# Decays, up projections and gates of a hybrid attention block placed at other points of the program

### Which function is being tuned?

```python
proj = h @ w_in[l]
hq, hf, hi, hg, cq, ckv, kidx, widx = jnp.split(proj, IN_SPLITS, axis=-1)
# mixer A, gated recurrence: 4 heads, state 128x128, chunks of 64
f = lb + (1.0 - lb) * sigmoid(hf); kf = 1.0 - f; b = cumsum(log(f))      # the decays
q_dec = silu(hq) * exp(b); k_inv = kf * exp(-b)
scores = where(causal, q_dec @ k_inv.T, 0); o_intra = scores @ hi
d_state = (kf * exp(b_last - b)).T @ hi
state = exp(b_last) * state + d_state                                    # over 8 chunks
o_a = rms_norm(o_intra + q_dec @ state, norm_g) * silu(hg)               # the gates
# mixer B: an indexer keeps 128 keys per query, then 8 heads of 64
q = rms_norm(cq) @ w_q_up; k, v = split(rms_norm(ckv) @ w_kv_up)         # the up projections
idx_score = sum_i w_i * relu(q_idx_i @ k_idx.T); sel = top_k(idx_score, 128)
o_b = softmax(q @ k[sel].T * scale - slopes * dist) @ v[sel]
h = layer_norm(ALPHA * h + concat(o_a, o_b) @ w_out, ln1)
h = layer_norm(ALPHA * h + moe_ffn(h), ln2)      # 64 experts, 8 per token, 1 shared
```

### What was edited?

Four things move, and one scratch buffer with them. (1) VectorE computes the decays of heads 0 to 2 ahead of tile 1's selection, and head 3's after it, followed by the normalisation of the kv latent (`normed_kv`). (2) ScalarE's order of logarithms, exponentials, relus, queries and inputs is rewritten to fit. (3) The twelve up projections (qu, ku, vu) leave the place after tile 1's logits and are issued just before and in steps 0 to 3 of attention. (4) All eight gate units (hg0 to hg7) are projected in the recurrence, two per head, each with its own Silu; the joint Silu over 128x1024 is gone. Steps of the output projection, the transposes and the residual are renumbered, and the reload of x is split in two. The states' buffer lies elsewhere, so that the kv weights stay in place longer.

```diff
-        states = at(46336, 2, NCH, DV)
+        states = at(18432, 2, NCH, DV)
 # order of the PSUM units
         logits(1)
-        for m in range(4):
-            unit(f"qu{m}", "up_a", m + 1)
-        for m in range(4):
-            unit(f"ku{m}", "up_a", 4 + m + 1)
-        for t in range(NT):
-            unit(f"vu{t}", "up_a", 8 + t + 1)
...
-                unit(f"hg0{h}", "gate_a", h + 1)
+                unit(f"hg{2 * h}", "gate_a", 2 * h + 1)
                 unit(f"dsa{h}", "st_v", 7 * h + 7)
                 unit(f"dsb{h}", "st_v", 7 * h + 6)
+                unit(f"hg{2 * h + 1}", "gate_a", 2 * h + 2)
...
-        GATE_AT = (0, 1, 2, 3)
-        MIXT_AT = (4, 5, 6, 7)
-        OUT_STEP = {8: (0, 0), 9: (0, 1), 11: (1, 0), 12: (1, 1), 15: (2, 0), 16: (2, 1)}
+        MIXT_AT = (3, 4, 5, 6)
+        OUT_STEP = {7: (0, 0), 9: (0, 1), 11: (1, 0), 13: (1, 1), 15: (2, 0), 16: (2, 1)}
+        UPS_AT = {-1: ("qu0", "ku0"), 0: ("qu1", "ku1", "vu0"), 1: ("qu2", "ku2", "vu1"), 2: ("qu3", "ku3", "vu2"),
+                  3: ("vu3",)}
 # DMA queue
+            sp.wait_ge(S["o_a"], HG)
+            sp.dma_start(acc[:, 0:2], x_tiles[:, 0:2]).then_inc(S["ld_xr"], 16)
             sp.wait_ge(S["oT_a"], HG)
-            sp.dma_start(acc, x2.rearrange("(t p) d -> p t d", p=P)).then_inc(S["ld_xr"], 16)
+            sp.dma_start(acc[:, 2:NT], x_tiles[:, 2:NT]).then_inc(S["ld_xr2"], 16)
 # ScalarE (before: sigmoids 1-3, qidx, relus(1), the 12 up copies, Ln of 4 heads, Exps of 4 heads,
 #  relus(2), queries, relus(3), inputs)
+            forget(1)
+            forget(2)
+            index_queries(0)
+            for h in range(HG - 1):
+                forget_log(h)
+            forget(HG - 1)
+            index_queries(1)
+            for i in range(IH):
+                relu(1, i)
+            for h in range(HG - 1):
+                decay(h)
+            queries(0)
+            queries(1)
+            forget_log(HG - 1)
+            for i in range(IH):
+                relu(2, i)
+            decay(HG - 1)
+            queries(2)
+            queries(3)
+            relu(3, 0)
+            relu(3, 1)
+            inputs_of(0)
+            relu(3, 2)
+            relu(3, 3)
+            inputs_of(1)
...
-                if g in GATE_AT:
-                    n = GATE_AT.index(g)
-                    act.wait_ge(S["units"], made(f"hg1{n}"))
-                    copy(gate[:, n, 256:512], bank(f"hg1{n}")[:, 0:256]).then_inc(S["gr_a"], 1)
-                    if n == NT - 1:
-                        act.wait_ge(S["gr_a"], NT)
-                        a.activation(gate[:, :, 256:512], gate[:, :, 256:512], ACT.Silu).then_inc(S["gate_a"], 1)
 # VectorE
-            dve.wait_ge(S["sqrt_a"], 3)
-            link(v.reciprocal(rt[:, 0], rt[:, 0]))
-            v.scalar_tensor_tensor(ckT, ckT, gkv[:, 0:1], rt[:, 0], ALU.mult, ALU.mult).then_inc(S["norm_v"], 1)
+            def normed_kv():
+                dve.wait_ge(S["sqrt_a"], 3)
+                link(v.reciprocal(sqk, sqk))
+                v.scalar_tensor_tensor(ckT, ckT, gkv[:, 0:1], sqk, ALU.mult, ALU.mult).then_inc(S["norm_v"], 1)
...
+            decays(range(HG - 1))
             for t in range(1, NT):
                 n = (t + 1) * P
                 if t == 2:
-                    decays()
+                    decays([HG - 1])
+                    normed_kv()
...
-                dve.wait_ge(S["gate_p"], NT if h < 2 else 2 * NT)
+                dve.wait_ge(S["gate_p"], 2 * NT)
...
-            MIXER_STEP = {2: 0, 3: 1, 5: 2, 6: 3}
-            RES_STEP = {9: (0, 0), 10: (0, 1), 12: (1, 0), 13: (1, 1)}
+            MIXER_STEP = {1: 0, 2: 1, 3: 2, 4: 3}
+            RES_STEP = {8: (0, 0), 10: (0, 1), 12: (1, 0), 14: (1, 1)}
 # TensorE
-            for j in range(4):
-                up(f"qu{j}", [wq_up[:, k, j * P:(j + 1) * P] for k in range(2)], [cqT[:, 0], cqT[:, 1]], 2)
-            pe.wait_ge(S["norm_v"], 3)
-            for j in range(4):
-                up(f"ku{j}", [wkv_up[:, j * P:(j + 1) * P]], [ckT], 1)
-            for t in range(NT):
-                up(f"vu{t}", [ckT[:, t * P:(t + 1) * P]], [wkv_up[:, AW:2 * AW]], 1)
...
-                    values_in("hg", 0, h)
+                    values_in(f"hg{2 * h}", h // 2, 2 * h % NT, 64)
...
+                    values_in(f"hg{2 * h + 1}", h // 2, (2 * h + 1) % NT, 64)
...
+            pe.wait_ge(S["norm_v"], 3)
+            ups(-1)
             for g in range(STEPS):
+                ups(g)
                 if g < PAIRS:
                     scores(g)
-                if g in GATE_AT:
-                    values_in("hg", 1, GATE_AT.index(g))
```

More of the change, by code:

```diff
@@ L195, in hybrid_block @@
             ld_ln2 ld_rt ld_sgu ld_sdn consts const_step units xT_a xT_v lat_a kx_a wi_v sig_a f_v lnf_a
-            dist_a qsc_v wk_a gr_a r_sig sqrt_a norm_v xc_v sqk_a kn_v qidx_a relu_a idxs_v up_a exp_a dec_p qs_a vh_a gate_a
+            dist_a qsc_v wk_a ld_xr2 r_sig sqrt_a norm_v xc_v sqk_a kn_v qidx_a relu_a idxs_v up_a exp_a dec_p qs_a vh_a gate_a
             gate_p bsum_v kd_a sc_a sc_p st_v o_a sq_a rsq_a oa_v oT_a smax_v prob_a norm2_v pT_a pv_a
@@ L264, in hybrid_block, with up_units @@
         STEPS = PAIRS + 3
-        GATE_AT = (0, 1, 2, 3)
-        MIXT_AT = (4, 5, 6, 7)
-        OUT_STEP = {8: (0, 0), 9: (0, 1), 11: (1, 0), 12: (1, 1), 15: (2, 0), 16: (2, 1)}
+        MIXT_AT = (3, 4, 5, 6)
+        OUT_STEP = {7: (0, 0), 9: (0, 1), 11: (1, 0), 13: (1, 1), 15: (2, 0), 16: (2, 1)}
+        UPS_AT = {-1: ("qu0", "ku0"), 0: ("qu1", "ku1", "vu0"), 1: ("qu2", "ku2", "vu1"), 2: ("qu3", "ku3", "vu2"),
+                  3: ("vu3",)}
+        up_no = {name: n + 1 for n, name in enumerate(name for at_step in UPS_AT.values() for name in at_step)}
+        def up_units(g):
+            for name in UPS_AT.get(g, ()):
+                unit(name, "up_a", up_no[name])
         def tile_of(g):
@@ L274, in heads_of @@
             return 2 * m, 2 * m + 1
+        up_units(-1)
         for g in range(STEPS):
+            up_units(g)
             if g < PAIRS:
@@ L279, in hybrid_block @@
                     unit(f"S{g}{'ab'[u]}", "smax_v", 2 * g + u + 1)
-            if g in GATE_AT:
-                unit(f"hg1{GATE_AT.index(g)}", "gr_a", GATE_AT.index(g) + 1)
             if 0 <= g - 2 < PAIRS:
@@ L378, in _ @@
             cols = [512, 768, 0, 256, 1024, 1280, 1536, 1792]
-            last_use = ["hf1", "hf3", "hq1", "hq3", "hi03", "hi13", "hg03", "hg13"]
+            last_use = ["hf1", "hf3", "hq1", "hq3", "hi03", "hi13", "hg3", "hg7"]
             for j, c in enumerate(cols):
@@ L394, in _ @@
             sp.dma_start(w_o[:, 0:4], w_out_v[:, 0:4]).then_inc(S["ld_wo"], 16)
-            sp.wait_ge(S["units"], made("hg13"))
+            sp.wait_ge(S["units"], made("hg7"))
             sp.dma_start(w_o[:, 4:KD], w_out_v[:, 4:KD]).then_inc(S["ld_wo"], 16)
+            x_tiles = x2.rearrange("(t p) d -> p t d", p=P)
+            sp.wait_ge(S["o_a"], HG)
+            sp.dma_start(acc[:, 0:2], x_tiles[:, 0:2]).then_inc(S["ld_xr"], 16)
             sp.wait_ge(S["oT_a"], HG)
-            sp.dma_start(acc, x2.rearrange("(t p) d -> p t d", p=P)).then_inc(S["ld_xr"], 16)
+            sp.dma_start(acc[:, 2:NT], x_tiles[:, 2:NT]).then_inc(S["ld_xr2"], 16)
             sp.dma_start(ln_g, ln1_g[0:1, :].broadcast_to([P, DM])).then_inc(S["ld_ln"], 16)
@@ L541, in _ @@
                 g.memset(sv[0:CHUNK, :, CHUNK:P], 0.0).then_inc(S["sc_p"], 1)
-                pool.wait_ge(S["gate_a"], h + 1)
-                gated_norm(0, h)
-            pool.wait_ge(S["gate_a"], NT + 1)
-            for t in range(NT):
-                gated_norm(1, t)
+                for n in (2 * h, 2 * h + 1):
+                    pool.wait_ge(S["gate_a"], n + 1)
+                    gated_norm(n // NT, n % NT)
             pool.wait_ge(S["units"], made(f"sg{NT - 1}"))
@@ L638, in _, with forget, index_queries, forget_log @@
             a.activation(rt[:, 2], bank("var_k"), ACT.Sqrt, bias=eps_t[:, 1:2], scale=1.0 / P).then_inc(S["sqrt_a"], 1)
-            a.activation(rt[:, 0], bank("ss_ckv"), ACT.Sqrt, bias=eps_t[:, 0:1], scale=1.0 / KVR).then_inc(S["sqrt_a"], 1)
-            for h in range(1, HG):
+            a.activation(sqk, bank("ss_ckv"), ACT.Sqrt, bias=eps_t[:, 0:1], scale=1.0 / KVR).then_inc(S["sqrt_a"], 1)
+            def forget(h):
                 act.wait_ge(S["units"], made(f"hf{h}"))
                 a.activation(lf[:, h], bank(f"hf{h}"), ACT.Sigmoid).then_inc(S["sig_a"], 1)
-            for m in range(2):
+            def index_queries(m):
                 act.wait_ge(S["units"], made(f"qidx{m}"))
                 copy(qiT[:, m], bank(f"qidx{m}")).then_inc(S["qidx_a"], 1)
[L646 to L667, removed]
+            def forget_log(h):
                 act.wait_ge(S["f_v"], h + 1)
                 a.activation(lf[:, h], lf[:, h], ACT.Ln).then_inc(S["lnf_a"], 1)
-            for h in range(HG):
+            def decay(h):
```

(72 more changed lines are left out.)

### What does the profiler show before the change?

How to read it: one execution, slowest core, us unless ns; L and a number is a source line. 1 busy time by engine, 2 the same in 40 slices (tenths; PEclk the granted TensorE clock), 3 DMA queues, 4 the chain that set the end, 5 groups by cost and what they waited for, 6 DMA issues and landing times.

```text
span 1054.4 us, 17237 instructions
## 1 busy us (share of the span) xinstructions
PE 935.2 (89%) x6706; PEld 417.4 (40%) x6706; DVE 387.0 (37%) x932; ACT 231.4 (22%) x460; POOL 165.5 (16%) x163
## 2 busy tenths in 40 slices
PE   7999897989999989999999999989989989999000
PEld 4444486754456443333333333333333333333000
DVE  1159897354455632112221221221111111211598
ACT  1325411353323012111211111211111111111010
POOL 3000601010000111111121111121111111111451
PEclk9999998989999999999999999999999989999655
DMA  8022212026007628999999999999999999983791
GB/s 283 1 92 108 80 45 115 1 80 250 0 1 277 263 78 324 413 395 407 412 402 418 397 400 389 384 403 393 364 412 379 365 418 360 376 351 133 320 370 40
DMA packets 59800, 281.99 MB, mean 267 GB/s; under 512 B 9808, under 2 KB 20304, under 8 KB 32752
## 3 DMA queue, kind: packets, MB, share of 16 engines
q1 hardware_dynamic: 45648, 247.76, 59.3%
q0 software_dynamic: 14112, 33.68, 8.3%
HBM read 268.82 MB, written 29.36 MB: 283 GB/s over the span
## 4 chain that ended last, share of the span: by engine, by line
PE 67%; DVE 15%; DMA 14%; issue 1%; ACT 1%; SPq 1%; POOL 0%; DVEq 0%; POOLq 0%; ACTq 0%
PE ps L1583 26%; PE ps L1606 12%; DMA arena<-in_w_e_up 12%; PE ps L1454 5%; PE ps L1287 5%; DVE arena L1252 5%; PE ps L1571 3%; DVE arena L928 3%; PE ps L1515 3%; DVE top L926 3%; PE ps L1372 2%; PE ps L1508 1%; PE ps L1424 1%; PE ps L1444 1%; PE ps L1503 1%
## 5 line engine op out<-in xcount | busy, mean ns | idle before, releaser
L1583 PE MATMUL ps<-arena 128*32 128x512 f32 x3072 | 347.5, 605 | 12.8 <-DMA arena<-in_w_e_up 12.8
L613 ACT ACTIVATE arena<-ps 128x512 f32<-128x512 f32 (+6 forms) x255 | 137.1, 575 | 309.6 <-PE ps L1606 148.7
L1583 PEld LDWEIGHTS ps<-arena 128*32 128x32 f32 x3072 | 96.3, 111 | 222.4 <-issue 207.6
L1606 PE MATMUL ps<-arena 128*32 128x512 f32 x1536 | 173.6, 592 | 0.6 <-ACT arena L613 0.6
L1191 DVE SCALAR_TENSOR_TENSOR arena<-ps,slot_v,arena 128x256 f32<-128x256 f32 x48 | 23.3, 485 | 322.5 <-ACT arena L814 322.5
L569 POOL DMA_INDIRECT y_rows<-arena,idx_s x48 | 48.2, 1004 | 475.1 <-DVE arena L1198 464.0
L1606 PEld LDWEIGHTS ps<-arena 128*32 128x32 f32 x1536 | 49.7, 110 | 115.2 <-issue 114.4
L814 ACT ACTIVATE arena<-ps 128x256 f32<-128x256 f32 x48 | 18.5, 385 | 315.8 <-PE ps L1583 315.8
L1287 PE MATMUL ps<-arena 128*128 128x512 f32 x176 | 78.9, 605 | 5.9 <-ACT arena L682 4.0
L1198 DVE COPY arena<-ps 128x512 f32<-128x512 f32 x48 | 33.2, 692 | 124.0 <-PE ps L1606 124.0
L1571 PEld LDWEIGHTS ps<-ident,arena 128*128 128x128 f32 x384 | 46.5, 194 | 41.5 <-issue 39.9
(11 more groups left out here) (242 smaller groups left out, 732.1 us busy)
## 6 DMA issues: line engine op xcount, KB each, us to landing
arena<-in_w_e_gate SPq DMA_DIRECT2D x64, 1024.0 KB, 9.8
arena<-in_w_e_up SPq DMA_DIRECT2D x64, 1024.0 KB, 20.7
arena<-in_w_e_down SPq DMA_DIRECT2D x64, 1024.0 KB, 21.1
arena<-y_rows SPq DMA_DIRECT2D x16, 1024.0 KB, 12.1
arena<-in_w_in SPq DMA_DIRECT2D x8, 1024.0 KB, 5.5
arena<-in_w_out SPq DMA_DIRECT2D x2, 2048.0 KB, 9.5
arena<-in_x SPq DMA_DIRECT2D x4, 512.0 KB, 4.8
arena<-in_x SPq DMA_DIRECT2D x1, 2048.0 KB, 7.9
```

The costliest lines, as they stand in the source:

```text
L613: return a.activation(o, i, ACT.Copy)
L1583: last = m(ps[c * QUAD:(c + 1) * QUAD, 2 + i2(r), :], xgT[:, i2(r), k * P + c * QUAD:k * P + (c + 1) * QUAD], w[:, :, k], start=k == 0, st ...
L1606: last = m(ps[c * QUAD:(c + 1) * QUAD, 5 + half, :], heT_x[:, i2(r), k * P + c * QUAD:k * P + (c + 1) * QUAD], w[:, k, half * 512:(half + ...
```

### How long did it take before?

| | before |
|---|---|
| median of 3 runs | 1065.32 us (1063.26 to 1066.34) |
| the profiled execution's own time | 1056.15 us |
| its span | 1054.4 us |
| TensorE busy | 935.2 us (89%) |
| VectorE busy | 387.0 us (37%) |
| ScalarE busy | 231.4 us (22%) |
| GpSimd busy | 165.5 us (16%) |
| mean granted TensorE clock | 0.946 |

### What happened to the run time?

New time over old: 1.0035, so close to no change.

The changed kernel takes 1067.78 us (median of 18 runs, 1063.92 to 1071.7), the kernel before 1063.62 us beside it. The ratio is 1.0035 with a 95% interval of 1.0021 to 1.0048: slower by 3.7 us (the medians differ by 4.2), where 5 us faster was forecast. One of the 18 executions of the kernel before took 3127.56 us, the only slow one, and the ratio is that of the others.

The account below looks back on a forecast made before the run. VectorE's selection was taken to bound the changed part first, then TensorE from the first head's states on. Terms -7.8 + 11.2 - 6 - 2.5 gave about -5 us: 1060 us, range 1054.5 to 1066.

Parts of the forecast that it names:

- The evenly spaced output projection brings 2 to 3 us: In attention, spacing the output projection's units evenly over the steps was to save 2 to 3 us, summed as -2.5.
- VectorE reaches the states 7.8 us sooner: Three heads' decays fit VectorE's 9.28 us wait before tile 1's selection; the first head's states come at about 167.3.
- 11.2 us more work behind the wait: After TensorE's idle for the first head's states: up projections 14.0 added, one gate unit (3.5) less, 0.7 of state product more.
- The joint Silu's stall goes, -6 us: In attention's first tile, the joint Silu's TensorE idle and lowered clock cost about 6.4 us; 6 us expected back.
- The new idle of TensorE around 126 to 133 costs nothing: A TensorE unit waits for a relu released by tile 3's selection; no cost, as VectorE is still the later one.
- The one way named to end slower: First tile still starves, ScalarE carrying twelve up copies there; +3.4 us stands alone, 1068.7 us; slower had chance 0.11.
- Up to the last part: The forecast's terms without the output projection's: states sooner -7.8, work after the wait +11.2, joint Silu -6 us.
- The rival: Follow-ups' claim: the loss is up projections moved behind the recurrence's wait, at full length, 14 us; no chance given.

Follow-up runs that it names:

- Two other places for them: Changed kernel with up projections back after tile 1's logits: 1067.14 us; with them after tile 2's logits, tile 3's relus partly behind the recurrence's inputs on ScalarE: 1071.37 us.
- two kernels here: Changed kernel with up projections back after tile 1's logits, 1067.14 us; second, with them after tile 2's logits and tile 3's relus ahead of the recurrence's inputs, 1061.86 us.

### Why was the prediction wrong?

The forecast was 5 us faster, 1060 us; measured were 1067.78, 3.7 us slower by the ratio to the kernel before. The main cause is a pair of added waits for a PSUM bank in the output projection's part of attention. TensorE's units take seven banks in turn, so each waits until the unit seven places earlier has been read. The change spreads the early output units over steps 7, 9, 11 and 13, so that each is followed by a step without one. Four times, instead of twice, a score unit then waits for the bank of an output unit until VectorE has done its residual. Each wait costs 2.0 us: 1.1 us idle, and 0.9 us because two score units that run at the same time are split. With the old steps put back alone the kernel took 1062.28 us, ratio 0.9996 to the kernel before, by the ratios 4 us less than the changed one; with the spacing kept and VectorE's residual moved ahead of its work on the scores, all four waits went and it took 1057.16 us, ratio 0.9948.

Point by point:

- *The evenly spaced output projection brings 2 to 3 us.* This is the step that failed, and it failed in its sign: the two added waits cost 4.0 us. The stretch came out 5.3 us longer in the profile; the granted clock was 0.91 there at 280 to 300 us, where one output unit took 8.15 us instead of 7.13 and the matmuls ahead of it 1.50 instead of 0.88, 1.6 us in all. The execution with the old steps put back lost 1.6 us in the same way, so these aren't counted to the spacing. Even spacing was taken to be good in itself, with no row behind the 2 to 3 us. The ring was not followed: the unit seven places on from an output unit is a score unit, and what decides is whether another output unit's 7 us lie between.
- *VectorE reaches the states 7.8 us sooner.* Right mechanism, 6.4 us measured. Tile 2's selection started 7.15 us sooner. The rest went in selections that ran while GpSimd worked: one operation over 128x256 took 1.15 us instead of 0.35, and two over 128x512 in tile 3's selection took 0.90 instead of 0.49 and 1.09 instead of 0.69.
- *11.2 us more work behind the wait.* Right mechanism, 10.2 us measured. It shows as +10.6 us in the recurrence, which has three gate units more behind the wait, less 0.4 in the first tile, where up projections (14.4 us) stand in place of four gate units (14.8 us).
- *The joint Silu's stall goes, -6 us.* Right mechanism, too large: -4.6 us with the 0.4 of the exchange above, so 4.2 us. The granted clock rose from 0.84 to 1.00 in that part. Short waits for ScalarE's copies were left (0.5 us in two pieces), and three pairs of score units took 0.94 to 1.02 us instead of 0.70.
- *The new idle of TensorE around 126 to 133 costs nothing.* Right: it idled 6.8 us for that relu and still waited another 5.1 us for the states.
- The one way named to end slower was a first tile that still starves. It didn't: TensorE was busy for 34.32 of its 35.12 us. The time it gave, 1068.7 us, is close to the 1067.78 measured by chance alone, as the mechanism was another.

Up to the last part, then, the forecast was -2.6 us and the profiles show -0.4. With the old steps put back, so two waits on either side, the changed kernel is 0.4 us ahead of the one before (ratio 0.9996, 0.9978 to 1.0015). With the residual moved ahead on either side it is 2.3 us ahead (0.9948 and 0.9970), though there the kernel before had a new wait of 1.0 us. Which is nearer isn't settled: at that point two executions of the same program differ by 1.4 us (the changed kernel, and the one with the old steps put back) and by 1.7 (the kernel before, and the one with its residual moved).

The rival, that the loss is the moved up projections at their full 14 us, doesn't hold. With them moved ahead, behind tile 2's logits, the kv normalisation early and ScalarE's relus ordered so that VectorE didn't wait, the kernel took 1061.86 us (0.9994), by the ratios 4 us less than the changed one and not 14: in the first tile they mostly fill time in which TensorE would wait. So their place costs something too, but the forecast had counted that work, and it came out within 1 us of its term. Two other places for them made new waits on VectorE, of 7.3 and 11.6 us, and gave 1067.14 and 1071.37 us.

### What carries over to other kernels?

When an order of units in a ring of buffers changes, find for each moved unit the one that reuses its buffer, and compare the work between them with the time until the reader has read: two long units side by side cover each other, one alone is exposed. The cheaper cure is often on the reader's side; here one VectorE operation moved ahead of its neighbours shortened the profiled stretch by 8.3 us, more than the whole change had been hoped to bring. And work taken out of a part that waits for latency gives back only a fraction of its length: 14.4 us taken out shortened attention's first tile by 5.0 and 7.4 us in two kernels here, and the second kernel by some 4 us.

### What did the hardware show?

Two matmuls that each use 64 rows ran at the same time: both score units in 0.92 us, one alone in 0.91. The Trainium skill, "TensorEngine Tiling (Array Packing)", section "Key Properties", says that different tiles of the array can execute in parallel. The trace agrees. A wait between two such units cost its idle time and a unit's length besides: 1.12 us idle, and 2.02 us in all.

VectorE's operation over 128x256 at 98.14 us, which took 1.15 us instead of 0.35 (0.35 is its time in the kernel with the up projections at their old place), ran beside this one of GpSimd in the kernel after:

```profile
97.88 1.27 POOL L533 TENSOR_TENSOR arena<-arena 128x512 f32<-128x512 f32 x1
```

It ended at 99.29, just behind GpSimd's end at 99.15; the MAX8 ahead of it, 0.43 us, beside the same operation, wasn't slowed. The Trainium skill, "SBUF — State Buffer", section "Who interferes with whom", names a port pair that VectorE and GpSimd share, held exclusively for a whole instruction. The trace agrees only roughly: VectorE's operation ended 0.14 us behind GpSimd's, sooner than the 0.35 us that it takes by itself, and GpSimd's spans are rough in a profile. That it is this port wasn't tested.
